# A third key buffer for a third weight buffer, and sample chunks every 2.75 steps, in a hybrid decoder layer

### Which function is being tuned?

```python
qa, ka, va, ga, xb, gb, qc, kc, vc, gc = project(x, ln_pre, w_in)    # rms_norm(x) @ w_in, 1024 x 3072
# prompt
a_core = diff_attn_prompt(heads_qk(qa), heads_qk(ka), va4, lam)
# samples: past keys and values through the page table
k_past = cache_a_k[l][page_table].reshape(bs, n_pages * PAGE_SIZE, H_A, 2, DK_A)
v_past = cache_a_v[l][page_table].reshape(bs, n_pages * PAGE_SIZE, H_A, DV_A)
a_core = diff_attn_sample(heads_qk(qa), heads_qk(ka), va4, k_past, v_past, lam)
# both
y = jnp.concatenate([a, b, c], axis=-1) @ w_out                      # each gated by SiLU
return x + rms_norm(y, ln_post)
```

### Which lines change?

A key chunk comes every 11/4 steps and has three buffers; the third lies in the space of the third raw weight tile. Value chunks begin at step 47 and come every 11/4 steps. A weight load waits for the low-part split of the tile two before it, where it was three. The exchange of the last sample's maximum takes the same step distances as the others.

```diff
-K_FIRST, V_LAG = 1, 16
+K_FIRST, V_FIRST = 1, 47
 def k_step(n):
-    return K_FIRST + 3 * n
+    return K_FIRST + 11 * n // 4
 def v_step(m):
-    return k_step(m + V_LAG)
+    return V_FIRST + 11 * m // 4
...
-MAX_LAGS = {b: (3, 4, 6, 7, 8, 10) if b < NB - 1 else (1, 2, 3, 3, 4, 6) for b in range(NB)}
+MAX_LAGS = {b: (3, 4, 6, 7, 8, 10) for b in range(NB)}
...
-        wraw = [at(f"wraw{i}", [P, KT, P]) for i in range(3)]
+        wraw = [at(f"wraw{i}", [P, KT, P]) for i in range(2)]
+        kbuf_w = at("kbuf2", [P, CH, W_BR])
...
-        kbuf = [at(f"kbuf{i}", [P, CH, W_BR]) for i in range(2)]
+        kbuf = [at(f"kbuf{i}", [P, CH, W_BR]) for i in range(2)] + [kbuf_w]
...
             def load_w(t):
-                if t >= 3:
-                    sp.wait_ge(wl_done, t - 2)
+                if t >= 2:
+                    sp.wait_ge(wl_done, t - 1)
...
-                    sp.wait_ge(wl_done, NT - 2)
+                    sp.wait_ge(wl_done, NT - 1)
                     sp.dma_start(mask_a[:], a["c_mask_a"]).then_inc(mask_in, 16)
...
-                    sp.wait_ge(wl_done, NT - 1)
+                    sp.wait_ge(wl_done, NT)
                     sp.dma_start(mask_c[:], a["c_mask_c"]).then_inc(late_in, 16)
...
             def load_k(n):
-                if n >= 2:
-                    pool.wait_ge(k_used, n - 1)
+                if n >= 3:
+                    pool.wait_ge(k_used, n - 2)
...
-                    if n + 2 < NK:
-                        load_k(n + 2)
+                    if n + 3 < NK:
+                        load_k(n + 3)
...
-            for n in range(2):
+            for n in range(3):
                 load_k(n)
```

More of the change, by code:

```diff
@@ L327, in build @@
         x_in = [sem(f"x_in{i}") for i in range(3)]
-        w_landed = [sem(f"w_in{i}") for i in range(3)]
-        k_in = [sem(f"k_in{i}") for i in range(2)]
+        w_landed = [sem(f"w_in{i}") for i in range(2)]
+        k_in = [sem(f"k_in{i}") for i in range(3)]
         v_in = [sem(f"v_in{i}") for i in range(3)]
@@ L499, in load_w @@
             def load_w(t):
-                if t >= 3:
-                    sp.wait_ge(wl_done, t - 2)
+                if t >= 2:
+                    sp.wait_ge(wl_done, t - 1)
                 c = TILES[t][1]
-                sp.dma_start(wraw[t % 3][:], w_in[:, :, c:c + P]).then_inc(w_landed[t % 3], 16)
+                sp.dma_start(wraw[t % 2][:], w_in[:, :, c:c + P]).then_inc(w_landed[t % 2], 16)
             pt = a["page_table"].rearrange("b j -> j b")
@@ L719, in split_w @@
                     pool.wait_ge(proj, 3 * (t - 1))
-                pool.tensor_tensor(wl[t % 2][:], wraw[t % 3][:], wh[t % 2][:].bitcast(F32), ALU.subtract)\
+                pool.tensor_tensor(wl[t % 2][:], wraw[t % 2][:], wh[t % 2][:].bitcast(F32), ALU.subtract)\
                     .then_inc(wl_done, 1)
             def load_k(n):
-                if n >= 2:
-                    pool.wait_ge(k_used, n - 1)
+                if n >= 3:
+                    pool.wait_ge(k_used, n - 2)
                 b, c = divmod(n, NCH)
-                pool.indirect_dma_start(kbuf[n % 2][:].rearrange("p s d -> p (s d)"), None, ck,
+                pool.indirect_dma_start(kbuf[n % 3][:].rearrange("p s d -> p (s d)"), None, ck,
                                         bass.IndirectOffsetOnAxis(ap=index[:, b:b + 1], axis=0),
-                                        element_offset=c * CH * W_BR).then_inc(k_in[n % 2], 16)
+                                        element_offset=c * CH * W_BR).then_inc(k_in[n % 3], 16)
             def load_v(m):
@@ L841, in split_w @@
             def split_w(t):
-                act.wait_ge(w_landed[t % 3], 16 * (t // 3 + 1))
+                act.wait_ge(w_landed[t % 2], 16 * (t // 2 + 1))
                 if t >= 2:
                     act.wait_ge(proj, 3 * (t - 1))
-                act.activation(wh[t % 2][:], wraw[t % 3][:], ACT.Copy).then_inc(wh_done, 1)
+                act.activation(wh[t % 2][:], wraw[t % 2][:], ACT.Copy).then_inc(wh_done, 1)
             def x_high(i):
@@ L1231, in k_chunk @@
                 b, c = divmod(n, NCH)
-                dve.wait_ge(k_in[n % 2], 16 * (n // 2 + 1))
+                dve.wait_ge(k_in[n % 3], 16 * (n // 3 + 1))
                 if c == 0:
@@ L1238, in k_chunk @@
                     dve.wait_ge(ex_done, b - 1)
-                link(dve.tensor_tensor(prod[:], kbuf[n % 2][:], qrep[b % 2][:].unsqueeze(1).to_broadcast([P, CH, W_BR]),
+                link(dve.tensor_tensor(prod[:], kbuf[n % 3][:], qrep[b % 2][:].unsqueeze(1).to_broadcast([P, CH, W_BR]),
                                        ALU.mult))
```

### Where does the old version spend its time?

How to read it: one execution, slowest core, us unless ns; L and a number is a source line. 1 busy time by engine, 2 the same in 40 slices (tenths; PEclk the granted TensorE clock), 3 DMA queues, 4 the chain that set the end, 5 groups by cost and what they waited for, 6 DMA issues and landing times.

```text
span 819.4 us, 11828 instructions
## 1 busy us (share of the span) xinstructions
PE 735.7 (90%) x4406; PEld 591.7 (72%) x4406; DVE 524.1 (64%) x845; ACT 335.6 (41%) x730; POOL 286.2 (35%) x195
## 2 busy tenths in 40 slices
PE   3699989999969998899899998998696799989996
PEld 2599988888857787788656675666475666678884
DVE  6746684556348487686678857977758774871222
ACT  7523322313202222222248557677277665561011
POOL 2233554565535455556324315302206520000000
PEclk9799999999989999999969678898696689999999
DMA  7752777887588689767822522102102401612321
GB/s 231 232 170 79 211 213 248 282 268 245 161 300 265 210 293 336 262 222 242 288 86 64 104 56 62 27 1 78 52 2 84 148 1 58 21 55 103 103 103 52
DMA packets 80243, 123.31 MB, mean 150 GB/s; under 512 B 13751, under 2 KB 57063, under 8 KB 80186
## 3 DMA queue, kind: packets, MB, share of 16 engines
q0 software_dynamic: 18432, 67.12, 25.4%
q1 hardware_dynamic: 61754, 55.43, 23.1%
HBM read 109.79 MB, written 12.77 MB: 150 GB/s over the span
## 4 chain that ended last, share of the span: by engine, by line
PE 63%; DVE 15%; DMA 8%; ACT 5%; issue 5%; POOL 2%; SPq 0%; ACTq 0%; DVEq 0%; POOLq 0%
PE ps L1766 8%; PE ps L1827 7%; PE ps L1768 7%; PE ps L1767 7%; PE ps L1811 4%; DMA kbuf<-in_cache_a_k,index 4%; PE ps L1899 4%; PE ps L1900 4%; PE ps L1901 4%; PE ps L1794 3%; PE ps L1741 3%; PE ps L1796 2%; DMA qrep_c<-q_d 2%; PE ps L1795 2%; PE ps L1844 2%
## 5 line engine op out<-in xcount | busy, mean ns | idle before, releaser
L1766 PE MATMUL ps<-xh,wh 128*128 128x344 f32 x576 | 194.7, 338 | 1.5 <-DVE xl L1182 1.5
L1767 PE MATMUL ps<-xl,wh 128*128 128x344 f32 x576 | 185.4, 322 | 0.0
L1768 PE MATMUL ps<-xh,wl 128*128 128x344 f32 x576 | 185.3, 322 | 0.0
L1239 DVE TENSOR_TENSOR prod<-kbuf,qrep 128x1024 f32<-128x1024 f32 x64 | 84.0, 1312 | 81.1 <-DMA kbuf<-in_cache_a_k,index 80.1
L1766 PEld LDWEIGHTS ps<-xh,wh 128*128 128x128 f32 x576 | 109.6, 190 | 23.0 <-issue 22.5
L727 POOL DMA_INDIRECT kbuf<-in_cache_a_k,index x64 | 73.2, 1144 | 116.5 <-DVE sc L1241 101.6
L1767 PEld LDWEIGHTS ps<-xl,wh 128*128 128x128 f32 x576 | 109.7, 190 | 0.0
L1768 PEld LDWEIGHTS ps<-xh,wl 128*128 128x128 f32 x576 | 109.5, 190 | 0.0
L735 POOL DMA_INDIRECT vbuf<-in_cache_a_v,index x64 | 69.0, 1078 | 91.1 <-PE ps L1741 77.1
L720 POOL TENSOR_TENSOR wl<-wraw,wh 128x1024 fp32r<-128x1024 f32 x24 | 60.7, 2529 | 66.2 <-ACT wh L845 66.2
L1001 ACT ACTIVATE E<-T,negmax 128x128 f32<-128x128 f32 (+7 forms) x96 | 73.6, 769 | 24.7 <-DVE negmax L1380 24.5
(11 more groups left out here) (259 smaller groups left out, 1252.4 us busy)
## 6 DMA issues: line engine op xcount, KB each, us to landing
wraw<-in_w_in SPq DMA_DIRECT2D x24, 512.0 KB, 8.2
gate_d<-passing SPq DMA_DIRECT2D x8, 516.0 KB, 4.6
TMP<-gate_d SPq DMA_DIRECT2D x8, 516.0 KB, 3.6
xraw<-in_x_prompt SPq DMA_DIRECT2D x8, 512.0 KB, 4.1
out<-nat SPq DMA_DIRECT2D x8, 512.0 KB, 5.4
kc<-in_w_out SPq DMA_DIRECT2D x8, 512.0 KB, 3.6
x_res<-in_x_prompt SPq DMA_DIRECT2D x8, 512.0 KB, 4.1
out<-y_sb SPq DMA_DIRECT2D x8, 512.0 KB, 2.8
```

The costliest lines, as they stand in the source:

```text
L1239: link(dve.tensor_tensor(prod[:], kbuf[n % 2][:], qrep[b % 2][:].unsqueeze(1).to_broadcast([P, CH, W_BR]), ALU.mult))
L1766: pe.matmul(pr, wh[t % 2][:, k, :], xh[:, k, cols], start=(k == 0), stop=False)
L1767: pe.matmul(pr, wh[t % 2][:, k, :], xl[:, k, cols], start=False, stop=False)
L1768: ins = pe.matmul(pr, wl[t % 2][:, k, :], xh[:, k, cols], start=False, stop=(k == KT - 1))
```

### How fast was the old version?

| what | before |
|---|---|
| time, median of 3 runs | 825.62 us (821.18 to 828.92) |
| the profiled execution: time, span | 821.29 us, 819.4 us |
| TensorE busy | 735.7 us (90%) |
| VectorE busy | 524.1 us (64%) |
| ScalarE busy | 335.6 us (41%) |
| GpSimd busy | 286.2 us (35%) |
| projection stage: first projection matmul on the chain, last row maximum on the chain | 38.43 us, 402.03 us |
| TensorE busy in 100 to 200, 200 to 300, 300 to 400 us | 96.58, 90.27, 94.77 us |
| share of the 16 DMA engines in 100 to 200, 200 to 300, 380 to 400 us | 0.80, 0.74, 0.90 |
| mean granted TensorE clock | 0.915 |

### What was predicted before the run?

TensorE was taken to set the pace in the projection stage, 192 steps of 1.9 us. The sum was 825.6 - 3.5 - 3 + 1.5 = 820.6 us; the forecast was 820.5 us, range 810 to 830 us.

### Faster or slower?

Change in run time: +2.0%.

The changed kernel is slower: 841.42 us, median of 4 runs (840.8 to 844.4), against 826.51 us; ratio 1.0197, 95% interval 1.014 to 1.0253. The profiled execution took 841.97 us, with a span of 840.1 us and a mean granted TensorE clock of 0.898; before it was 821.29, 819.4 and 0.915.

The account below looks back on a forecast made before the run.

Parts of the forecast that it names:

- A third buffer: Projection stage: a third key buffer should end most of VectorE's 80.1 us of waits for key chunks, counted as slack.
- half of three small waits of TensorE: Projection stage: TensorE waits 2.5, 2.4 and 2.3 us for VectorE's small results behind key chunks; half counted, 3.5 us gained.
- The wait of 7.2 us: TensorE's one longer wait for VectorE, from the window cache's query broadcast; the change leaves it alone.
- The last maximum: Last sample's row maximum, at 402 us, and the exchange behind it leave the attention stage's start: 3 us gained.
- Five value chunks: Five more value chunks fall into the projection stage; their matmuls move, none vanish: counted as 0.
- The weight ring: Projection stage: two-buffer weight loads wait for a later split, holding ScalarE, which drains banks late: 1.5 us lost.
- late weights: Five or six loads hold ScalarE, then TensorE, about 3 us each: about 836 us; slower by over 1% given 0.13.

### Why was the prediction wrong?

The prediction was 820.5 us, between 810 and 830 us; measured were 841.42 us, the other way. The main cause is the new schedule, not the buffers. The buffers by themselves make the kernel faster: with the third key buffer and the two weight buffers under the old schedule it took 812.25 us, ratio 0.9821. The schedule on top of them costs 29.2 us; on the old buffers it took the kernel from 827.25 to 855.36 us, a cost of 28.1 us.

Where it costs. Between the traces of the changed kernel and of its buffers under the old schedule lie 28.9 us (840.1 and 811.2), most of it in two stretches: projection tiles 13 to 19 took 141.83 us in place of 121.37, and all that follows the projection 424.54 in place of 416.39. Of the 20.5 us in tiles 13 to 19, 13.7 are TensorE's idle time (22.9 against 9.2 us). The rest is a lower granted clock behind the waits (0.93 against 0.96) and three more value chunks at about 0.75 us. From tile 13 on, TensorE passes maxima back and forth with VectorE for two branches, which share one bank of PSUM, the memory that TensorE writes to, and hold each other up in it. Chunks every 2.75 steps moved branch A's exchanges from steps 118, 142 and 166 to 108, 130 and 152. Three of them then fall among branch C's maxima (steps 104 to 168), where before two did and the third came at their end, and they meet C's at other steps, where VectorE's program has a key chunk or window scores first. That this mechanism costs time was shown from both sides: moving only three exchanges, with the chunks every 3 steps and the same buffers, took the kernel from 812.25 to 821.36 us; and letting VectorE do the exchange's small pieces ahead of the large ones took the changed kernel from 841.42 to 832.18 us (ratios to the kernel before: 0.9821 to 0.9938, and 1.0197 to 1.0078). Each is about a third of the 29.2 us. Another third, 9.2 us, came back when the changed kernel's last 16 value chunks returned to their old steps (841.42 to 832.19 us); whether that adds to the others was not run.

The steps of the prediction, one by one:

- *A third buffer ends most of the 80.1 us for which VectorE waits for keys; on the path this is worth 3.5 us, half of three small waits of TensorE.* For the buffers by themselves the mechanism was right and the size wrong. The waits fell to 24.0 us with the change and to 25.4 us with the buffers under the old schedule; there TensorE's idle time in tiles 13 to 19 fell from 15.0 to 9.2 us and that in tiles 0 to 12 from 3.4 us to none. The idle time thus fell by 9.2 us where 3.5 were counted. By medians these buffers gained 15 us; the traces place no more than about 8 of them.
- *The wait of 7.2 us stays.* It did, at 7.5 us; it waits for a broadcast that the change does not touch.
- *The last maximum leaves the start of the attention stage, 3 us.* Right in kind, smaller in size: it came at 383.0 us in place of 402.0. From the last projection matmul to the first masked scores on the chain it is 11.9 us (427.50 - 415.56) in place of 13.8 (415.96 - 402.21), a gain of 1.8 us, which is no more than two traces of the same instructions differ by (2.7 us in a stretch).
- *Five value chunks move and cost nothing.* Each costs about 0.75 us in the projection, 3.7 us in all. Whether the rest of the kernel gave that back can't be read, since it came out longer.
- *The weight ring costs 1.5 us, and late weights are the strongest way to a slower end, with 836 us.* Wrong. ScalarE waited 0.8 us in all for weights in the changed kernel, the median landing was 7.7 us, and the buffers alone were a gain. That the slower end came near this time is chance: it came by another way.
- *The step that failed:* the small waits of TensorE were taken for a mere echo of late keys, so the change could only shrink them, by 3.5 us. In the changed kernel TensorE's idle time in tiles 13 to 19 grew instead, from 15.0 us before to 22.9, and these tiles took 15.4 us longer. Nothing was asked of the steps on which the moved exchanges would land. The step tables give that without a run: 108 + 3, where TensorE turns A's maximum, and 104 + 7, where it spreads C's, are the same step, 111, and there a wait of 5.4 us stands.

What stays open. About 20 us of the schedule's 29.2 remain with VectorE's pieces put first: 17.3 us of idle time in tiles 13 to 19 against 9.2, the clock there, two more value chunks in tiles 0 to 12 and three in 13 to 19, and a longer time behind the projection; no run separates them further, and none moved the key chunks alone. The stretch behind the projection took 424.54 us in the changed kernel's trace, at a clock of 0.84, against 417.19 at 0.86 before. The idea that fewer value matmuls there let the clock fall did not hold: with the same value schedule in that stretch, it took 417.90 us with the schedule on the old buffers and 417.82 us with branch A's exchanges put back to their old place in a tile. What makes its low-clock stretches longer in one trace than in another was not found; the kernel before by itself took 817.81 us at a mean clock of 0.927 in one run and 829.75 us at 0.904 in another.

### What carries over to other kernels?

When a schedule of side work is made denser, write down for each small round trip between two engines the step it lands on and what stands ahead of it in the other engine's program; moving three of them by 2 to 6 steps cost 9 us here. Try the buffers and the pace apart: here the one was a gain of 15 us and the other a loss of 29, and together they looked like one bad idea. Read a difference between single traces only where it is larger than that between two traces of the same instructions, here 2.7 us in one stretch. Where the profile names no releaser for a wait, look for a shared buffer that still has to be read; the other engine's order of time shows by whom.

### What did the runs show of the hardware?

A wait of TensorE costs more than its length: behind a wait of 5.4 us the projection's matmuls started 0.28 us apart in place of 0.15, and a tile in which the engine was busy throughout took 18.86 us at a clock of 0.88, while with the buffers under the old schedule the same tile took 15.60 us at 1.00 (121 and 112 TensorE instructions, so a small part of the difference is work). And one and the same program can come out at different clocks: the kernel before took between 817.81 us at 0.927 and 829.75 us at 0.904. Among four kernels that share TensorE's work from the last projection matmul on (1886 instructions), that stretch took between 417.82 and 424.54 us, at 0.86 and 0.84.
